# Moving the V-row matmuls and the tile closings eight slots forward in a gather-bound expert layer

## The chip, the cores and the metric

The kernel runs on one core of a Trainium2 chip, in one launch. The metric is the device time of one execution in microseconds. Each engine of the core (TensorE, here PE, with its weight loads PEld; VectorE, DVE; ScalarE, ACT; GpSimd, POOL; SyncE, SP) works off its own instruction list in order and waits for others at semaphores. POOL issues the indirect DMAs, SP the plain ones.

## What is computed

One inference step of a two-layer decoder trunk over 512 prompt tokens and 64 sample tokens (8 sequences of 8). Layer 0 has latent attention (the sample tokens read a paged cache of 4096 positions), layer 1 sliding-window attention. Each is followed by the same kind of expert layer, PEER, in which every token picks 8 x 16 = 128 of 16,384 experts, and each expert is one row of a table U and one row of a table V, 1024 floats each:

```python
def peer(h, w_q, sub_keys, u_tab, v_tab):
    q = (xt @ w_q).reshape(n, PEER_HEADS, 2, PEER_HALF)
    s = jnp.einsum('nhpd,hpkd->nhpk', q, sub_keys)
    s_top, i_top = lax.top_k(s, PEER_TOPK)
    ...            # 16 x 16 sums of the two halves, the best 16 of them
    gates = jax.nn.softmax(best_s, axis=-1)
    ...
        u = u_tab[e_b]
        act = jax.nn.gelu(jnp.einsum('td,thkd->thk', x_b, u))
        return jnp.einsum('thk,thkd->td', g_b * act, v_tab[e_b])
```

All values are float32. For 576 tokens and 128 experts each, the U and V rows of one layer are 604 MB, and both layers together 1208 MB of the 1391 MB that the program moves.

## The kernel before

The program runs in stages: modulation vectors, latent attention of the prompt, expert layer 0, window attention, expert layer 1, final norm. The change lies in `peer_rows` (from L1409), which does the gathers of both expert layers and is written once for both.

**Tiles and slots.** The tokens are four tiles of 128 prompt tokens and one of 64 sample tokens. The work of a layer is counted in 576 slots (`ALL`, L1417): 128 for each prompt tile and 64 for the sample tile. A U slot is one gather that brings, for each of 128 tokens, the U row of one of its experts (128 rows of 4 KB, 512 KB); `dot` (L1626) then multiplies it with the token vectors on DVE and sums along the row. A V slot is one gather that brings the 128 V rows of one token; `mix` multiplies them on PE with that token's 128 coefficients (L1993) into the token's row of an accumulator in two PSUM banks. Four slots are a group (`RG`), so there are 144 groups of each kind. A group is spoken of by its number: U 62, V 28, mix 28.

**Ring and order of the gathers.** All gathers go through a ring of 16 buffers. POOL (from L1578) issues U groups 0 to 33 alone, then U group g+34 and V group g in turn, then the last V groups alone. A U buffer comes free with its dot, a V buffer with the mix of its group. With 16 buffers taken in turn this means that while the two kinds alternate, the gathers of U group g wait for the dots of group g-2, and the gathers of V group g wait until mix g-2 is through.

**Order within an engine.** DVE, ACT and PE each run a loop over a step number `now` from 0 to `END` that says in which order the engine's own instructions stand; nothing ties the engines to the same `now` but the semaphores. On DVE, step `now` holds dot `now`. On PE, mix g stands at `now` = 136 + `MIX_AT` + 4g, on ACT the copy that fills its weight tile (L1866) four steps earlier. In layer 0 the cached attention of the sample tokens is woven into the same loops (`latent_steps`): 72 parts of four steps, 16 steps to 21 slots, so that they last to slot 383. Of one part, PE turns the keys of a stretch of cache (L2033, L2034), ACT copies them, PE makes the scores (L2042 to L2044), DVE takes the maximum and the bias (L1714, L1715), ACT the exponential (L1886), PE turns the probabilities (L2061), ACT copies them (L1897), PE multiplies with the cache (L2053) and DVE copies the result (L1724). Slots 384 to 492 of layer 0 hold the rest of that attention and the choice of experts for the sample tokens.

**Ends of tiles.** When the dots of tile t are done, DVE forms the last coefficients (L1634, step 128(t+1)+3) and PE turns them (`turn_coefs`, L2018, step 128(t+1)+4); the turned experts of the next tile come at L2008. When the last mix of tile t is through, DVE closes the tile (`add`, L1696 and L1699): it multiplies both accumulator banks with a gate and adds them to the residual. It stands at step 128(t+1) + 136 + `ADD_AT`. The first mix of tile t+1 clears the banks, so it waits for that closing.

Of the kernel before, what the change touches and what calls it, by code (L numbers as in the profile page):

```python
# [1228 lines left out]
def peer(nc, a, sbuf, sem, bank, x, ident, mod, mod_rows, stat, rstd, junk, layer, landed, psum, latent):  # L1229

    s = ExitStack()
    n_tiles = NT if latent is None else NTP
    h2 = sbuf(s, f"h2_{layer}", [P, NT, D])
    best = sbuf(s, f"best{layer}", [P, NT, 2 * PH, TOPK])
    key = sbuf(s, f"key{layer}", [P, NT, 2 * PH, TOPK])
    ranks = dict(cand=sbuf(s, f"cand{layer}", [P, TOPK, TOPK]), rest=sbuf(s, f"rest{layer}", [P, TOPK * TOPK]),
                 best=sbuf(s, f"head_best{layer}", [P, TOPK]), place=sbuf(s, f"head_place{layer}", [P, TOPK], U32),
                 all_best=sbuf(s, f"all_best{layer}", [P, HK]), all_places=sbuf(s, f"all_places{layer}", [P, HK], U32))
    if latent is not None:
        load_modulation(nc, sem, mod, mod_rows, 1, kinds=(0,))  # L1240
    hT = sbuf(s, f"hT_{layer}", [P, DC, NT * P]) if latent is None else None
    peer_keys(nc, a, sbuf, sem, bank, x, ident, mod, stat, rstd, junk, n_tiles, NTP if hT is None else FIRST, layer, h2, hT, best, key, ranks)
    peer_rows(nc, a, sbuf, sem, bank, x, ident, mod, junk, stat, layer, h2, hT, best, key, ranks, mod_rows, landed, psum, latent)
    s.close()
# [164 lines left out]
def peer_rows(nc, a, sbuf, sem, bank, x, ident, mod, junk, stat, layer, h2, hT_all, best, key, ranks, mod_rows, landed, psum, latent=None):  # L1409
# [7 lines left out]
    ALL = NTP * HK + PAIRED  # L1417
    GROUPS = ALL // RG
    LAG = HK // RG + 2
    MIX_AT, ADD_AT = 10, 8  # L1420
    END = ALL + LAG * RG + MIX_AT + 1
    ST = NTP * HK - HK
    row_buf = [sbuf(s, tag + f"rows{i}", [P, D]) for i in range(RING)]
# [826 lines left out]
```

How the kernel before makes its waits and increments, by code:

```python
    def step(self, ins):  # L75
        ins.then_inc(self.done, 1)
        self.n += 1
        self.eng.wait_ge(self.done, self.base + self.n)
# [5 lines left out]
    def end(self, per):  # L85
        assert self.n == per, (self.n, per)
        self.eng.wait_ge(self.done, self.base + self.n)
# [2 lines left out]
def wait_apart(eng, sem, value, settled):  # L91
    if isinstance(value, int):
        eng.wait_ge(sem, value)
        return
    value = eng.to_reg(value)
    eng.wait_ge(*settled)
    eng.wait_ge(sem, value)
# [86 lines left out]
        @block.sync  # L186
        def _(sp):
            sp.dma_start(c9[0:1, :], a["c_prompt"]).then_inc(c_in, 16)
            sp.dma_start(c9[1:DB + 1, :], a["c_sample"]).then_inc(c_in, 16)
            sp.dma_start(ident[:], a["k_ident"]).then_inc(c_in, 16)
            sp.dma_start(x[:, 0:NTP, :], a["x_prompt"].rearrange("b (t p) d -> p (b t) d", p=P)).then_inc(loaded, 16)
            for half in range(2):
                sp.dma_start(x[half * NS:(half + 1) * NS, NTP, :], a["x_sample"].rearrange("b t d -> (b t) d")).then_inc(loaded, 16)
            sp.wait_ge(loaded, 48)
# [1 line left out]
        @block.scalar  # L196
        def _(act):
            act.wait_ge(c_in, 48)
            nc.scalar.activation(e9[:], c9[:], ACT.Exp, scale=-1.0).then_inc(e_done, 1)
            act.wait_ge(cT_ps, 1)
            nc.scalar.copy(cT[:], bank[0][:, 0:DC * (DB + 1)].rearrange("p (c n) -> p c n", c=DC)).then_inc(cT_done, 1)
# [11 lines left out]
        @block.tensor  # L213
        def _(pe):
            pe.wait_ge(silu_done, 3)
            for c in range(DC):
```

## Time and profile before

| | us |
|---|---|
| median of three runs (lowest, highest) | 5077.88 (5067.76, 5083.65) |
| profiled execution, its own time | 5087.1 |
| span from first to last instruction in it | 5085.1 |
| PE busy / DVE busy / POOL busy in the span | 3085.6 / 2584.1 / 2417.4 |
| DMA over the span | 1390.8 MB, 274 GB/s |

The expert layer 0 lies between about 830 and 2790 us, the expert layer 1 between about 3460 and 5065 us. Busy shares over the whole span mix stages with different limits, so the rows below are taken stretch by stretch. The DMA share in a row of stretches is the mean busy share of the core's 16 DMA engines; it goes slightly above 1 where all of them are loaded.

### The profile page before, as it was taken

Reading aid. Unit: us, or ns where it says so; the run is one execution under the profiler, and the core shown is the slowest. Engines: PE = TensorE matmul, PEld = TensorE weight load, DVE = VectorE, ACT = ScalarE, POOL = GpSimd, SP = SyncE. Lnnn points to the kernel's source line nnn. Section 1 sums busy time; section 2 is a strip of 40 time slices with the busy share of each in tenths; the row PEclk is TensorE's granted clock in tenths of the full one; section 3 lists DMA queues with packets and bytes.
Section 4 is the critical chain, followed back from the end, with each engine's and each line's share of the span. In section 5 each row is a group of like instructions: output and inputs, shape, how many; then the busy total and the mean of one; then the engine's idle time right before and its main releaser. Section 6 shows DMA issues by size and latency. Waiting matters only on the chain. (4 is left out here: it accounts for less than half of the span.)

```text
span 5085.1 us, 39703 instructions
## 1 busy us (share of the span) xinstructions
PE 3085.6 (61%) x11123; PEld 1306.7 (26%) x11123; DVE 2584.1 (51%) x6341; ACT 575.0 (11%) x1597; POOL 2417.4 (48%) x2411
## 2 busy tenths in 40 slices
PE   2477885666655665454477777863355455466477
PEld 0135543332322232131011345452221011011011
DVE  1115357984554563466420255258987466565410
ACT  0012111231111111000000022010000000000000
POOL 0010002765656566766775000004467777677675
PEclk8689888887778877777689865776677868766789
DMA  9400024988889889998999200136799999999998
GB/s 344 167 6 0 33 68 146 348 301 291 326 326 334 320 327 347 341 360 313 378 409 360 77 5 10 46 101 255 278 383 409 402 384 409 379 409 409 380 409 346
DMA packets 528026, 1390.78 MB, mean 274 GB/s; under 512 B 84690, under 2 KB 195347, under 8 KB 526932
## 3 DMA queue, kind: packets, MB, share of 16 engines
q0 software_dynamic: 331776, 1208.11, 61.7%
q1 hardware_dynamic: 195652, 180.27, 11.2%
q8 instruction: 74, 1.21, 0.1%
q14 instruction: 92, 0.75, 0.0%
q10 hardware_dynamic: 432, 0.44, 0.0%
HBM read 1384.24 MB, written 6.09 MB: 273 GB/s over the span
## 5 line engine op out<-in xcount | busy, mean ns | idle before, releaser
L1993 PE MATMUL bank<-px_rows,px_weight 128*32 128x512 f32 x4608 | 1296.0, 765 | 669.9 <-DMA px_rows<-in_peer_v,px_experts_T 481.6
L1587 POOL DMA_INDIRECT px_rows<-in_peer_v,px_experts_T x1152 | 1176.2, 1021 | 675.6 <-PE bank L1993 345.5
L1587 POOL DMA_INDIRECT px_rows<-in_peer_u,px_experts x1152 | 1188.3, 1031 | 482.0 <-issue 308.3
L1626 DVE SCALAR_TENSOR_TENSOR px_rows<-px_rows,h 128x1024 f32<-128x1024 f32 x576 | 693.9, 1223 | 686.6 <-DMA px_rows<-in_peer_u,px_experts 678.7
L1626 DVE SCALAR_TENSOR_TENSOR px_rows<-px_rows,bank 128x1024 f32<-128x1024 f32 x576 | 691.4, 1220 | 462.2 <-DMA px_rows<-in_peer_u,px_experts 445.5
L1993 PEld LDWEIGHTS bank<-px_rows,px_weight 128*32 128x32 f32 x4608 | 243.0, 128 | 1655.8 <-issue 812.3
L2053 PE MATMUL bank<-px_room 128*128 128x256 f32 x512 | 152.5, 449 | 88.2 <-DVE px_room L1724 88.2
L2061 PE MATMUL bank<-ident,px_room 128*128 128x128 f32 x256 | 55.5, 355 | 206.8 <-ACT px_room L1886 206.8
L1866 ACT COPY px_weight<-px_coef_T 128x4 f32<-128x4 f32 x256 | 49.1, 197 | 1045.5 <-PE bank L1993 1045.4
L2053 PEld LDWEIGHTS bank<-px_room 128*128 128x128 f32 x512 | 107.7, 221 | 153.1 <-issue 137.6
L1592 POOL MEMSET px_weight<- 128x252 f32 x4 | 1.1, 308 | 288.9 <-POOLq L1293 288.9
L2042 PE MATMUL bank<-px_room,qlT 128*128 128x512 f32 x128 | 84.2, 744 | 82.6 <-ACT px_room L1882 82.6
L1886 ACT ACTIVATE px_room<-bank,px_bias 128x512 f32<-128x512 f32 (+1 forms) x72 | 46.5, 646 | 671.6 <-DVE px_bias L1715 671.4
L1015 POOL COPY wt_qs<-qkv 128x1024 f32 x4 | 4.2, 1039 | 241.7 <-POOLq L1058 143.4
L2033 PE MATMUL bank<-ident,px_room 128*128 128x128 f32 x512 | 115.7, 329 | 0.0
L1385 PE MATMUL bank<-pk_hT,pk_w 128*128 128x512 f32 x256 | 115.3, 604 | 0.0
L272 PE MATMUL bank<-mr_w,cT 128*9 128x512 f32 x384 | 55.2, 739 | 95.9 <-DMA mr_w<-in_w_mod 95.9
L995 PE MATMUL bank<-sp_w,sp_hT 128*128 128x512 f32 x240 | 106.6, 605 | 5.9 <-DVE qkv L962 5.1
L1696 DVE TENSOR_TENSOR junk<-bank,mod_prompt 128x512 f32<-128x512 f32 x16 | 10.3, 683 | 195.3 <-PE bank L1993 195.3
L2131 PE MATMUL bank<-hT,px_kw 128*128 128x384 f32 x256 | 104.2, 569 | 0.0
L1309 POOL TENSOR_TENSOR pk_rms_inv<-pk_squares,stat 128x4 f32<-128x4 f32 (+1 forms) x2 | 0.4, 196 | 217.7 <-ACT junk L1320 217.7
L2061 PEld LDWEIGHTS bank<-ident,px_room 128*128 128x128 f32 x256 | 36.3, 177 | 238.1 <-ACT px_room L1886 237.6
(379 smaller groups left out, 4142.1 us busy)
## 6 DMA issues: line engine op xcount, KB each, us to landing
mr_w<-in_w_mod SPq DMA_DIRECT2D x24, 2048.0 KB, 20.0
px_room<-in_cache_mla_ckv SPq DMA_DIRECT2D x256, 128.0 KB, 4.9
px_rows<-in_peer_u,px_experts POOLq DMA_INDIRECT x1152, 7.7
px_rows<-in_peer_v,px_experts_T POOLq DMA_INDIRECT x1152, 8.5
pk_w<-in_peer_w_q SPq DMA_DIRECT2D x32, 512.0 KB, 3.8
px_room<-in_peer_w_q SPq DMA_DIRECT2D x16, 512.0 KB, 16.0
px_kw<-in_peer_w_q SPq DMA_DIRECT2D x16, 512.0 KB, 7.4
mod_prompt<-mod_rows SPq DMA_DIRECT2D x4, 1536.0 KB, 6.1
```

The costliest lines, as they stand in the source:

```text
L272: last = pe.matmul(bank[STRIPS * (r % 2) + j][strip(j), :], cT[:, c, :], w[r % 2][j][:, c, :], start=(c == 0), stop=(c == DC - 1))
L995: last = pe.matmul(bank[2 + n][:], hT[:, c, :], w[:, c, n * 512:(n + 1) * 512], start=(c == 0), stop=(c == DC - 1))
L1385: last = pe.matmul(wide[:, 0:F], w[p][:, c, :], hT[:, c, 0:F], start=(c == 0), stop=(c == DC - 1))
L1587: pool.indirect_dma_start(row_buf[n % RING][:], None, table, offset(ap=row_numbers, axis=0)).then_inc(landed[n % RING], 16)
L1626: nc.vector.scalar_tensor_tensor(out=u[:], in0=u[:], scalar=1.0, in1=h, op0=ALU.mult, op1=ALU.mult, accum_out=dots[:, t % 2, slot % HK:slo ...
L1866: nc.scalar.copy(weight[g % WB][:, :, STRIP - 1], columns[:, :, first // RG]).then_inc(S_w, 1)
L1993: last = pe.matmul(bank[half][strip * STRIP:(strip + 1) * STRIP, :], weight[g % WB][:, i, STRIP - 1 - column:2 * STRIP - 1 - column], row_ ...
L2033: pe.transpose(bank[2 + c][:, j * P:(j + 1) * P], page[:, j, c * P:(c + 1) * P], ident[:])
L2042: pe.matmul(out, qlT[:, 0, b, :], k0, start=True, stop=False)
L2053: last = pe.matmul(bank[7][:, 0:KL], probsT[:, j * P:(j + 1) * P], page[:, j, 0:KL], start=(j == 0), stop=(j == GP - 1))
L2061: last = pe.transpose(bank[6][:, j * P:(j + 1) * P], probs[:, j * P:(j + 1) * P], ident[:])
L2131: last = pe.matmul(bank[6][:, 0:LATER * P], kw[i % 2][:, c, :], hT_all[:, c, FIRST * P:NT * P], start=(c == 0), stop=(c == DC - 1))
```

## The change

Two numbers in `peer_rows` change. `MIX_AT` goes from 10 to 2: on PE every mix, and on ACT every weight copy, stands eight slots (two groups) further forward among the instructions of its engine. `ADD_AT` goes from 8 to 0: on DVE every closing but the last stands eight dots further forward. `END` follows `MIX_AT` and only sets where the loops stop. POOL and SP keep their order, and no instruction is added or taken out.

```diff
     LAG = HK // RG + 2
-    MIX_AT, ADD_AT = 10, 8
+    MIX_AT, ADD_AT = 2, 0
     END = ALL + LAG * RG + MIX_AT + 1
```

On PE, in layer 0 where the first mixes stand among the attention's steps (L2043, L2044 scores; L2053 product with the cache; L2063 turning of a part's probabilities; L1993 one mix):

```order
 L2043 MATMUL bank<-ckvTS,qlT 128x64
 L2044 MATMUL bank<-kpeT,qpT 128x64
+L1993 MATMUL bank<-px_rows,px_weight 32x512 x8
 L2053 MATMUL bank<-px_room 128x256 x4
 L2063 MATMUL bank<-ident,px_room 64x128
```

Mix 0 now stands ahead of this product and this turning, which it followed before.

On PE, a few rows further on (L2033, L2034 turning of keys; L2042, L2043 scores of the next part):

```order
 L2033 MATMUL bank<-ident,px_room 128x128 x2
 L2034 MATMUL bank<-ident,px_room 32x128
+L1993 MATMUL bank<-px_rows,px_weight 32x512 x8
 L2042 MATMUL bank<-px_room,qlT 128x512
 L2043 MATMUL bank<-px_room,qlT 128x512
```

Mix 1 stands between the turning of the keys and the scores; from here on every place that held mix g holds mix g+2.

On DVE, in layer 1 at the closing of the third prompt tile (L1626 dots, L1634 coefficients, L1696 and L1699 the closing):

```order
 L1626 SCALAR_TENSOR_TENSOR px_rows,px_dots<-px_rows,bank 128x1024 x32
 L1634 TENSOR_TENSOR px_dots<-px_dots,px_e 128x32
-L1626 SCALAR_TENSOR_TENSOR px_rows,px_dots<-px_rows,bank 128x1024 x13
+L1626 SCALAR_TENSOR_TENSOR px_rows,px_dots<-px_rows,bank 128x1024 x5
 L1696 TENSOR_TENSOR junk<-bank,mod_prompt 128x512 x2
 L1699 TENSOR_TENSOR x<-x,junk 128x1024
-L1626 SCALAR_TENSOR_TENSOR px_rows,px_dots<-px_rows,bank 128x1024 x19
+L1626 SCALAR_TENSOR_TENSOR px_rows,px_dots<-px_rows,bank 128x1024 x27
 L1634 TENSOR_TENSOR px_dots<-px_dots,px_e 64x32 x2
 L1626 SCALAR_TENSOR_TENSOR px_rows,px_dots<-px_rows,bank 128x1024 x28
```

The closing follows the fifth dot after the coefficients and not the thirteenth.

## Rows read from the trace of the kernel before

**Rows 1.** Stretches: length, busy time of each engine, granted clock, DMA share, GB/s.

```profile
core 0: us, PE busy (x) PEld busy (x) DVE busy (x) ACT busy (x) POOL busy (x), PEclk, DMA share, GB/s
1100.00:1950.00 850.00, 524.70 (x2267) 256.10 (x2265) 464.61 (x926) 156.04 (x362) 520.68 (x480) 0.77 0.89 323
2050.00:2100.00 50.00, 24.09 (x80) 4.32 (x80) 21.80 (x35) 1.54 (x5) 29.62 (x27) 0.71 0.83 307
2300.00:2400.00 100.00, 38.81 (x166) 8.66 (x158) 63.06 (x130) 5.23 (x17) 71.59 (x59) 0.71 0.82 294
2450.00:2500.00 50.00, 19.02 (x70) 3.59 (x71) 21.89 (x35) 0.79 (x4) 32.18 (x34) 0.67 0.87 337
...
4100.00:4350.00 250.00, 145.23 (x386) 27.38 (x385) 157.62 (x295) 7.78 (x31) 189.98 (x197) 0.78 1.03 409
...
4700.00:4800.00 100.00, 40.56 (x145) 7.58 (x143) 46.50 (x76) 3.33 (x15) 65.28 (x70) 0.70 0.95 372
```

**Rows 2.** Waits of POOL from 1100 to 1950 us: total, times, longest.

```profile
POOL px_rows L1587 <- PE bank L1993: 193.3, 37, 11.4
POOL px_rows L1587 <- issue: 135.0, 442, 0.5
POOL px_rows L1587 <- DVE px_rows L1626: 1.3, 1, 1.3
```

**Rows 3.** Waits of PE from 1100 to 1950 us, longest first.

```profile
PE bank L2061 <- ACT px_room L1886: 173.9, 34, 10.9
PE bank L2053 <- DVE px_room L1724: 76.1, 15, 9.1
```

**Rows 4.** Timeline from 1498 us: start, length, engine, line, idle before and its end.

```profile
1499.64 1.11 PE L2061 MATMUL bank<-ident,px_room 128*128 128x128 f32 x4 [6.05 <-ACT px_room L1886]
...
1507.92 1.12 PE L2044 MATMUL bank<-px_room,qpT 32*128 32x512 f32 x2
...
1515.72 0.94 POOL L1587 DMA_INDIRECT px_rows<-in_peer_u,px_experts  x1 [0.32 <-issue]
...
1519.00 1.23 DVE L1626 SCALAR_TENSOR_TENSOR px_rows<-px_rows,h 128x1024 f32<-128x1024 f32 x1 [8.22 <-DMA px_rows<-in_peer_u,px_experts]
1520.15 0.69 DVE L1714 TENSOR_REDUCE px_ntop<-bank 128x1 f32<-128x512 f32 x1
...
1521.89 1.11 PE L2061 MATMUL bank<-ident,px_room 128*128 128x128 f32 x4 [10.93 <-ACT px_room L1886]
...
1522.93 3.22 PE L1993 MATMUL bank<-px_rows,px_weight 128*32 128x512 f32 x16
...
1526.47 0.94 POOL L1587 DMA_INDIRECT px_rows<-in_peer_v,px_experts_T  x1 [9.81 <-PE bank L1993]
...
1531.15 1.12 PE L2044 MATMUL bank<-px_room,qpT 32*128 32x512 f32 x2
```

**Rows 5.** Timeline of PE: mix 0 and mix 60 of layer 0.

```profile
1141.85 2.79 PE L1993 MATMUL bank<-px_rows,px_weight 128*32 128x512 f32 x12
...
1995.92 2.26 PE L1993 MATMUL bank<-px_rows,px_weight 128*32 128x512 f32 x16
```

**Rows 6.** The page's DMA issues: count, KB each, median us to landing.

```profile
px_rows<-in_peer_v,px_experts_T POOLq DMA_INDIRECT x1152, 8.5
```

**Rows 7.** Timeline from 4700 us, the end of layer 1's third tile.

```profile
4719.02 0.47 PE L2018 MATMUL bank<-ident,px_dots 128*128 128x128 f32 x1 [14.29 <-DVE px_dots L1634]
...
4723.37 0.93 POOL L1587 DMA_INDIRECT px_rows<-in_peer_v,px_experts_T  x1 [5.01 <-PE bank L1993]
...
4755.92 1.22 DVE L1626 SCALAR_TENSOR_TENSOR px_rows<-px_rows,bank 128x1024 f32<-128x1024 f32 x1 [5.19 <-DMA px_rows<-in_peer_u,px_experts]
...
4758.38 1.23 DVE L1699 TENSOR_TENSOR x<-x,junk 128x1024 f32<-128x1024 f32 x1
...
4758.40 5.12 PE L1993 MATMUL bank<-px_rows,px_weight 128*32 128x512 f32 x32 [22.70 <-DVE junk L1696]
4762.12 0.93 POOL L1587 DMA_INDIRECT px_rows<-in_peer_v,px_experts_T  x1 [9.24 <-PE bank L1993]
```

**Rows 8.** Timeline of PE, then of POOL, around the sample tokens' expert numbers.

```profile
2358.39 0.37 PE L2008 MATMUL bank<-ident,px_ijf 64*128 64x64 f32 x1 [29.28 <-DVE px_experts L1675]
...
2362.48 0.94 POOL L1587 DMA_INDIRECT px_rows<-in_peer_v,px_experts_T  x1 [8.89 <-PE bank L1993]
```

## The prediction

> **What bounds the kernel now.** I first read the stretches [rows 1], to see where the DMA engines have time left. From 4100 to 4350 us they are at a share of 1.03 and 409 GB/s: there nothing but bytes counts. From 1100 to 1950 us, where layer 0 weaves the cached attention into the gathers, they stand at 0.89, though POOL has 604 MB of rows to fetch in this layer and no other work. Three short stretches of layer 0 stand at 0.82 to 0.87, and in layer 1 three of 100 us each at 0.95 (the last is shown; 4000 to 4100 and 4350 to 4450 us read alike). These are the places where an order of instructions can be worth something.
>
> Then the waits of POOL in the long stretch [rows 2]: 193.3 us in 37 waits for a mix on PE to free V buffers, 1.3 us for DVE's dots; the 135 us of "issue" are 0.3 us before each of 442 gathers. So the ring is held up by V buffers. Third, the waits of PE there [rows 3]: it waits 173.9 us for probabilities from ACT and 76.1 us for a copy from DVE, and its list holds no wait for V rows. The rows have landed and PE has not come to them.
>
> The timeline shows the circle [rows 4]. POOL issues the last gather of U 62 at 1515.72 and stops: V 28 needs mix 26. On PE mix 26 stands behind L2061, whose input hangs on a maximum that DVE takes between two dots of U 62. The first of these rows land at 1519.00, the maximum is at 1520.15, L2061 at 1521.89, mix 26 at 1522.93, and POOL goes on at 1526.47 after 9.81 us. Thus the mix that frees the ring waits for a dot whose row is the newest one asked for: the queue has run dry by then. Mix 0 to mix 60 take from 1141.85 to 1995.92 us [rows 5], 14.23 us a group.
>
> At the end of a tile in layer 1 there are two holds [rows 7]. PE stands 14.29 us at L2018 for the last coefficients, with mixes of the old tile behind it, and POOL waits 5.01 us for one of them. Then the first mix of the new tile waits 22.70 us for DVE's closing, which stands behind a dot at 4755.92, and POOL waits 9.24 us for that.
>
> **The change part by part.** No instruction comes or goes, so all costs are waits that move.
>
> *Mixes two groups forward, long stretch.* The place that held mix 26 holds mix 28. V 30 then needs a PE place that hangs on U 62, not U 64: two groups of gathers, about 10 us of POOL at 1.24 us each [rows 4], lie between as slack. That is as long as the wait that goes (9.81), so POOL's 193.3 us should nearly vanish. What is late next are the DMA engines: from 0.89 to 1.03 is 850 x 0.14 / 1.03 = 115 us, the upper bound. In groups, 14.23 becomes 12.3.
>
> The price is that PE now comes to a mix before its rows. In the same rows: without its stop POOL would issue V 28 from 1516.96 on, the last gather at about 1520.7; with a median landing of 8.5 us [rows 6] the last row is there at 1529.2. PE reaches the place at 1522.93 and would be through after 3.22 us, at 1526.15; it is held some 3 us. Behind it stand keys, scores and probabilities of the attention, and DVE's dots wait behind its maxima. What does a part of the attention need? From L2061 to the end of the next scores 9.40 us (1499.64 to 1509.04) or 10.38 us (1521.89 to 1532.27), one mix included, and from the maximum to L2061 1.74 us: 11.1 to 12.1 us. A part spans 21/16 groups, so a third of a mix more: about 13.1 us. With 3.2 us of waiting in each of 1.31 mixes it is 17.3 us a part or 13.2 us a group, if all of it lies in that loop: 60 x (14.23 - 13.2) = 62 us gained. If none of it does, since PE already stands 250 us in this stretch waiting for ACT and DVE [rows 3], it is the 115 us. I take 85, near the middle; 12.8 us a group.
>
> The Trainium skill (TensorE: Matmul & The Clock Gate, Part 2: What happens when you issue a matmul) says that only weight loads are pulled ahead and matmuls stay in program order, which speaks against this change: a mix without its rows stops the attention behind it. By that rule alone the sum has no more than the 62 us here, and the slower case below is its extreme.
>
> *The same move at the ends of tiles and at L2008.* At L2018 one mix of the old tile stands behind the turn and not three, so POOL has two groups (some 20 us at the saturated pace) before it needs that mix, more than the 14.29 us of the hold. At L2008 PE stands 29.28 us for expert numbers and POOL waits 8.89 us behind it [rows 8]; the two mixes that were behind now go before. There DVE itself is busy (63 of 100 us [rows 1]), and U gathers wait for its dots, so I take half of 100 x 0.21 / 1.03 = 20 us: 10.
>
> *Closings eight dots forward.* The closing follows the fifth dot after the last coefficients. Its tile's last mix has to be through by then, or DVE waits and dots queue behind it; the mixes moved by the same eight slots, so the distance is kept. The new tile's first mix then waits for its rows and not for DVE: the 22.70 us go, with the 9.24 us of POOL. In layer 1 the ends of tiles are worth 3 x 100 x 0.08 / 1.03 = 23 us, of which I take 22; the DMA queue refills in a few gathers. In layer 0 the stretches from 2050 and 2450 us have room for 50 x 0.20 / 1.03 = 10 and 50 x 0.16 / 1.03 = 8 us; I take 8 and 7. If a closing did have to wait, its cover is the 5.19 us that DVE idles before a dot there [rows 7].
>
> *Weight copies on ACT* move with the mixes, 0.2 us each on an engine that is busy 156 of 850 us [rows 1]: nothing.
>
> The sum: 85 + 10 + 22 + 8 + 7 = 132 us. The profiled execution took 5087.1 us, which would become 4955; the median of the runs, 5077.9, is 9.2 us lower, and the prediction stands on it: 4946 us. The ceiling of all terms is 115 + 20 + 23 + 10 + 8 = 176 us, or 4902.
>
> One more rule bears on the ceiling. The Trainium skill (DMA: Bandwidth & Descriptors, Specifications) gives about 358 GB/s of HBM to a core; by it the long stretch, at 323 GB/s, could win 850 x (1 - 323/358) = 83 us and layer 1's tile ends nothing. The rows at 409 GB/s disagree, so the measurement decides.
>
> **Rivals.**
> - *The DMA engines fill up everywhere.* For it: POOL's waits (193 us) exceed what the shares allow (115), and PE is busy only 525 of 850 us. Against: the 3 us holds at mixes. It gives the ceiling, about 4902.
> - *The attention sets the pace.* PE's holds replace POOL's: the pace stays near 14 us a group, and only the ends of tiles and L2008 gain, 47 us, with up to 40 more: 4990 to 5031, say 5011. For it: parts already chain PE, ACT and DVE. Against: today's loop of 11 to 12 us stands against 14.23 x 21/16 = 18.7 us that a part takes.
> - *Slower: V rows stop the attention.* One mechanism, at each of 60 mixes from 1142 to 1996 us. A part has 18.7 - 13.1 = 5.6 us to spare, 4.3 us a mix. If a mix holds PE a whole landing, 8.5 us, the excess is 60 x 4.2 = 252 us, less 47: about 5283. It decides from 4.3 + 47/60 = 5.1 us a mix on. Against it: when the attention is late, PE comes to the next mix later too, while POOL has gone on, so the holds shrink by themselves.
> - *No change.* POOL's wait passes from V to U buffers, since U gathers need dots. For it: DVE waits for U rows in rows 4 and would be late itself. Against: POOL waited 1.3 us on dots in 850 [rows 2]. Then all stays at 5078.
>
> **How the numbers follow.** The forecast, with gains from 95 to 165 us (4913 to 4983), has 0.57; the ceiling 0.12; attention as pace 0.20; no change 0.04; slower 0.07. A measurement of this kernel tells about 0.3% (15 us) from nothing. Faster than that are the first three, 0.89; within it 0.04; slower 0.07. The range of 8 in 10 goes from 4885, a little under the ceiling because the lowest run before was 10 us under the median, to 5025, which leaves out the slower case, no change, and the worst of the third.
>
> **What would show it.** Right: POOL's wait for PE from the first mix to slot 384 falls from 193 us to under 50; the DMA share there rises above 0.98; a wait of L1993 for V rows appears on PE, 2 to 4 us a group; mix 0 to mix 60 take some 770 us; the holds of 22.70 and 9.24 us at tile ends are gone and layer 1's shares of 0.95 read 1.02 or more. Wrong: L1993 waits over 5 us a mix with the attention later than before; POOL waiting for DVE's dots instead; a DMA share that stays at 0.9.

## The result, and the profile after

The changed kernel takes 4882.45 us (median of 4 runs, 4877.07 to 4884.45), the kernel before 5080.18 in the same comparison: a ratio of 0.9613, interval 0.9595 to 0.9632, a gain of 198 us. I had forecast 132 and had called 176 the ceiling. The direction was right and the gain too small by a third; the time lies 2.6 us under the range.

The profiled executions, 5087.1 and 4884.45 us, differ by 202.7 us. Mixes are the marks between stages; mix 0 and mix 60 of layer 0 are those of [rows 5].

| stretch | before | after | gained | forecast |
|---|---|---|---|---|
| up to mix 0 of layer 0 | 1141.8 | 1127.5 | 14.3 | not named |
| mix 0 to mix 60, attention woven in | 854.1 | 697.4 | 156.7 | 85 |
| mix 60 to the last mix of layer 0 | 784.2 | 774.3 | 9.9 | 25 |
| from there to layer 1's last mix | 2283.2 | 2261.4 | 21.8 | 22 |

The woven stretch gained 71.7 us more than its term, about the whole miss; the 14.3 us that no term named and the 15.1 us too few behind mix 60 happen to cancel. Stretches of the kernel after, with the columns of [rows 1]:

```profile
1100.00:1950.00 850.00, 660.75 (x2576) 253.25 (x2574) 528.54 (x1038) 167.54 (x398) 648.15 (x567) 0.94 1.03 386
1128.00:1825.00 697.00, 559.54 (x2218) 218.27 (x2211) 453.23 (x909) 146.77 (x348) 544.45 (x476) 0.96 1.03 390
2129.00:2229.00 100.00, 54.44 (x188) 14.49 (x188) 76.55 (x171) 5.06 (x21) 79.89 (x67) 0.81 0.96 351
4500.00:4600.00 100.00, 53.74 (x150) 9.10 (x149) 51.41 (x84) 3.74 (x15) 73.86 (x79) 0.84 1.03 409
```

The 850 us of [rows 1] that held 480 gathers hold 567, and the DMA share went from 0.89 to 1.03, where I had put the bound. The third row holds the sample tokens' expert numbers, which read 0.82 before; the last is a tile's end in layer 1, which read 0.95.

Waits of POOL (the answer to [rows 2]) and of PE (to [rows 3]) from 1128 to 1825 us; total, times, longest:

```profile
POOL px_rows L1587 <- issue: 138.2, 453, 0.3
POOL px_rows L1587 <- DVE px_rows L1626: 10.3, 6, 3.8
POOL px_rows L1587 <- PE bank L1993: 7.8, 17, 1.5
```

```profile
PE bank L1993 <- DMA px_rows<-in_peer_v,px_experts_T: 78.4, 125, 4.6
PE bank L2042 <- ACT px_room L1882: 45.1, 27, 2.3
PE bank L2061 <- ACT px_room L1886: 9.5, 5, 3.6
```

POOL's 193.3 us for PE are 7.8. PE now waits at the mixes for rows and no longer for probabilities. What is left on POOL is its own work. Its gathers in this stretch (busy us and mean ns, then the idle time before them):

```profile
L1587 POOL DMA_INDIRECT px_rows<-in_peer_v,px_experts_T x239 | 278.7, 1166 | 79.0 <-issue 67.4 <-PE bank L1993 7.8 <-DVE px_rows L1626 3.8
L1587 POOL DMA_INDIRECT px_rows<-in_peer_u,px_experts x237 | 268.4, 1132 | 77.3 <-issue 70.8 <-DVE px_rows L1626 6.5
```

Busy 544.5 and pauses 138.2 make 682.7 of 697 us. POOL issues gathers without a stop, and eight of them take the 11.62 us of a group. Why a gather takes 1.15 us here, when those of [rows 4] took 0.94, the timeline shows (start, length, engine, line):

```profile
1500.91 0.94 POOL L1587 DMA_INDIRECT px_rows<-in_peer_v,px_experts_T  x1 [0.30 <-issue]
...
1502.10 1.21 DVE L1626 SCALAR_TENSOR_TENSOR px_rows<-px_rows,h 128x1024 f32<-128x1024 f32 x1
1502.16 1.97 POOL L1587 DMA_INDIRECT px_rows<-in_peer_v,px_experts_T  x1 [0.31 <-issue]
...
1505.69 1.22 DVE L1626 SCALAR_TENSOR_TENSOR px_rows<-px_rows,h 128x1024 f32<-128x1024 f32 x1 [0.89 <-DMA px_rows<-in_peer_u,px_experts]
...
1505.91 1.81 POOL L1587 DMA_INDIRECT px_rows<-in_peer_u,px_experts  x1 [0.30 <-issue]
```

A gather that starts inside a dot ends some 0.8 us after that dot's end (0.81 in the median of 219 such gathers): 1502.16 + 1.97 = 1504.13 against 1503.31, 1505.91 + 1.81 = 1507.72 against 1506.91. One that starts ahead of a dot takes 0.94. Over the stretch, 221 of the gathers meet a dot more than any other DVE work and take 1.29 us in the mean; those beside no DVE work take 0.94.

In layer 1 the dot reads the token vector from a PSUM bank. This is its tile end after the change, the answer to [rows 7]:

```profile
4542.05 1.28 DVE L1696 TENSOR_TENSOR junk<-bank,mod_prompt 128x512 f32<-128x512 f32 x2
...
4545.65 1.22 DVE L1626 SCALAR_TENSOR_TENSOR px_rows<-px_rows,bank 128x1024 f32<-128x1024 f32 x1
4545.80 0.94 POOL L1587 DMA_INDIRECT px_rows<-in_peer_v,px_experts_T  x1 [0.30 <-issue]
4546.13 5.67 PE L1993 MATMUL bank<-px_rows,px_weight 128*32 128x512 f32 x16 [4.56 <-DMA px_rows<-in_peer_v,px_experts_T]
...
4546.80 1.22 DVE L1626 SCALAR_TENSOR_TENSOR px_rows<-px_rows,bank 128x1024 f32<-128x1024 f32 x1
4547.05 0.94 POOL L1587 DMA_INDIRECT px_rows<-in_peer_u,px_experts  x1 [0.31 <-DVE px_rows L1626]
```

Two things are seen. Gathers that start inside a dot take 0.94 us there (so do 235 such gathers between 3552 and 4175 us, in the mean). And the closing at 4542.05 is ahead of the new tile's first mix, which waits 4.56 us for rows and no longer 22.70 for DVE.

The theory that this and the first experiments led to: **the woven stretch costs POOL's own time plus what holds POOL up.** The change took the second part away, and the first, not the DMA engines, is what is left. The rivals: the DMA engines at 1.03 (my prediction), the attention chain, and TensorE's granted clock, which rose from 0.77 to 0.94.

### The profile page after: what moved, and what is told of

It is laid out like the page before. It is cut to its first block and busy times, and to the rows that moved or that the text cites. A ratio compares the mean times of both kernels' runs of the same rounds, so it can differ in the third digit from the quotient of the medians.

```text
span 4882.4 us, 39703 instructions
## 1 busy us (share of the span) xinstructions
PE 3202.4 (66%) x11123; PEld 1277.8 (26%) x11123; DVE 2582.4 (53%) x6341; ACT 578.7 (12%) x1597; POOL 2446.8 (50%) x2411
## 5 line engine op out<-in xcount | busy, mean ns | idle before, releaser
L1993 PE MATMUL bank<-px_rows,px_weight 128*32 128x512 f32 x4608 | 1490.4, 709 | 786.9 <-DMA px_rows<-in_peer_v,px_experts_T 778.4
L1587 POOL DMA_INDIRECT px_rows<-in_peer_u,px_experts x1152 | 1218.6, 1058 | 512.1 <-issue 322.3
L1587 POOL DMA_INDIRECT px_rows<-in_peer_v,px_experts_T x1152 | 1175.6, 1020 | 412.7 <-issue 312.4
L1626 DVE SCALAR_TENSOR_TENSOR px_rows<-px_rows,bank 128x1024 f32<-128x1024 f32 x576 | 691.3, 1220 | 441.0 <-DMA px_rows<-in_peer_u,px_experts 424.3
L1626 DVE SCALAR_TENSOR_TENSOR px_rows<-px_rows,h 128x1024 f32<-128x1024 f32 x576 | 689.8, 1223 | 323.3 <-DMA px_rows<-in_peer_u,px_experts 316.0
L1993 PEld LDWEIGHTS bank<-px_rows,px_weight 128*32 128x32 f32 x4608 | 263.5, 119 | 1956.2 <-issue 1023.4
L2053 PE MATMUL bank<-px_room 128*128 128x256 f32 x512 | 132.4, 403 | 12.1 <-DVE px_room L1724 12.1
L1714 DVE TENSOR_REDUCE px_ntop<-bank 128x1 f32<-128x512 f32 (+1 forms) x72 | 45.9, 638 | 164.9 <-PE bank L2044 164.5
L2042 PE MATMUL bank<-px_room,qlT 128*128 128x512 f32 x128 | 78.2, 695 | 82.4 <-ACT px_room L1882 82.4
L1696 DVE TENSOR_TENSOR junk<-bank,mod_prompt 128x512 f32<-128x512 f32 x16 | 10.3, 684 | 195.2 <-PE bank L1993 195.1
L2053 PEld LDWEIGHTS bank<-px_room 128*128 128x128 f32 x512 | 94.9, 195 | 70.2 <-issue 59.0
L2125 PE MATMUL bank<-px_kskT,px_kqT 128*128 128x128 f32 x96 | 21.6, 383 | 113.2 <-ACT px_ksc L1970 112.5
L2033 PE MATMUL bank<-ident,px_room 128*128 128x128 f32 x512 | 95.7, 289 | 0.0
## 6 DMA issues: line engine op xcount, KB each, us to landing
px_rows<-in_peer_v,px_experts_T POOLq DMA_INDIRECT x1152, 12.8
```

What stands on the lines that cost most here:

```text
L1587: pool.indirect_dma_start(row_buf[n % RING][:], None, table, offset(ap=row_numbers, axis=0)).then_inc(landed[n % RING], 16)
L1626: nc.vector.scalar_tensor_tensor(out=u[:], in0=u[:], scalar=1.0, in1=h, op0=ALU.mult, op1=ALU.mult, accum_out=dots[:, t % 2, slot % HK:slo ...
L1714: kd.step(nc.vector.tensor_reduce(ntop[:, b % 2, g:g + 1], src, AX_X, ALU.max, negate=True))
L1993: last = pe.matmul(bank[half][strip * STRIP:(strip + 1) * STRIP, :], weight[g % WB][:, i, STRIP - 1 - column:2 * STRIP - 1 - column], row_ ...
L2033: pe.transpose(bank[2 + c][:, j * P:(j + 1) * P], page[:, j, c * P:(c + 1) * P], ident[:])
L2042: pe.matmul(out, qlT[:, 0, b, :], k0, start=True, stop=False)
```

## The experiments

Ratios are to the kernel before, run beside each. "Stretch" is mix 0 to mix 60 of layer 0 in the profiled execution. Edits add lines, so L1993 reads L1994 to L1998 and L1587 L1588 in some.

**One layer at a time.** In layer 0 alone, and in layer 1 alone:

```
-    MIX_AT, ADD_AT = 2, 0
+    MIX_AT, ADD_AT = (10, 8) if latent is None else (2, 0)    # layer 0 alone
+    MIX_AT, ADD_AT = (2, 0) if latent is None else (10, 8)    # layer 1 alone
```

> Mixes and closings forward in layer 0 alone (layer 1 as before). Theory (each layer gains by itself, the woven attention stretch carries nearly all): 181 us off, ratio about 0.964; mix 0 to mix 60 of layer 0 in some 697 us against 854, DMA share there 1.03; layer 1 keeps its three stretches at a share of 0.95. Rival (the gain of layer 0 needs layer 1's order too, or part of the 198 us is one of the run): under 165 us off.

> Mixes and closings forward in layer 1 alone. Theory: the three ends of tiles there, 22 us off (15 to 28), ratio about 0.9957, and layer 0 unchanged at 14.2 us a group. Rival (the ends of tiles are hidden by the DMA queue): under 8 us off.

Layer 0 alone: 4908.3 us, ratio 0.9663 (0.9644 to 0.9682), 173 us gained by the medians, stretch 700.0. Layer 1 alone: 5052.3 us, 0.9946 (0.9932 to 0.9960), 29 us. The parts add up to 3.91% against 3.87% for the whole, so they are independent as far as the intervals tell, and the excess over the forecast is layer 0's.

**Fewer bytes.** From the fifth stretch of cache pages on, 7/8 of each page load is left out, in the kernel before and in the one after:

```
+                    some = P if m < KR else 16
-   sp.dma_start(kv[slot][:, j, 0:KL], ...)
+   sp.dma_start(kv[slot][0:some, j, 0:KL], ...[0:some])       # the second load of a page likewise
```

> The kernel before, with 7/8 of each cache page load left out from the fifth stretch of pages on (the sample tokens' attention reads stale rows). In the woven stretch the page loads take 9.9% of the DMA engines' time, some 84 us. Theory (before the change the pace is set by mixes that stand behind the newest dot, not by the DMA engines): mix 0 to mix 60 stays within 30 us of 854, the DMA share falls from 0.89 to about 0.82. Rival (the DMA engines set the pace already): mix 0 to mix 60 shortens by 60 us or more.

> The changed kernel with the same 7/8 of page loads left out. Theory (after the change the DMA engines set the pace of the woven stretch): mix 0 to mix 60 shortens from 697 us to 625 to 645, at a share of 1.02 or more and near 409 GB/s; the program by 50 to 75 us. Rival (the attention's chain over PE, ACT and DVE sets the pace, 11.6 us a group): mix 0 to mix 60 stays above 680 us, and the DMA share falls to 0.93.

Before: 5059.25 us, 0.9962 (0.9949 to 0.9974), stretch 825.8 against 854.1 (847.5 in the run with layer 1 alone, whose layer 0 is as before). That is 22 to 28 us shorter, barely within the 30 that I had allowed: POOL's waits for PE are 169.9 us there and not 193.3, so before the change bytes still counted for a little. After: 4876.97 us, 0.9601 (0.9583 to 0.9618), stretch 694.1 against 697.4. This is the second kernel's stretch:

```profile
1119.00:1813.00 694.00, 554.76 (x2217) 218.18 (x2214) 453.15 (x909) 146.72 (x348) 549.10 (x476) 0.96 0.98 363
```

The engines moved 7% less per microsecond, and the time stayed. So the 16 DMA engines do not set the pace after the change, though their share read 1.03. My theory at that point, that they do, fell here.

**Half the way, and further.** The change moves mixes and closings 8 slots forward. One kernel moves them 4, the other 12, with ACT's weight copies left at the change's place:

```
-    MIX_AT, ADD_AT = 2, 0
+    MIX_AT, ADD_AT = 6, 4       # half the way
+    MIX_AT, ADD_AT = -2, -4     # further
```

> Half the move: mixes and weight copies four slots forward and not eight, closings four. Theory (slack of the ring: one group of gathers between a newest dot and the buffers that it holds up, where POOL waited 5 to 10 us): POOL still waits for mixes, some 60 to 100 us in the woven stretch; mix 0 to mix 60 between 740 and 800 us; the program 90 to 150 us under before. Rival (the holds at mixes cost as much as the ring's slack brings, so a place between is best): more than 198 us under before.

> Mixes and closings four slots further forward than in the change (numbers -2 and -4), the weight copies on ACT where the change has them. Theory (POOL's wait for mixes is gone already, 31 us in layer 0; PE only stands longer at mixes whose rows are not there): no gain, mix 0 to mix 60 of layer 0 from 697 to 715 or more, the program 0 to 60 us above the changed kernel (ratio to before 0.961 to 0.973). Rival (more slack helps further): a ratio under 0.957.

Half the way gives 4887.05 us, 0.9627 (0.9609 to 0.9646), stretch 690.2: all of the gain, where I expected a part. Further gives 4964.16, 0.9778 (0.9759 to 0.9797), stretch 765.5: 82 us slower than the change, more than I expected. First the waits half the way, then further:

```profile
POOL px_rows L1587 <- issue: 140.9, 462, 0.3
POOL px_rows L1587 <- PE bank L1993: 11.8, 9, 4.6
...
PE bank L1993 <- DMA px_rows<-in_peer_v,px_experts_T: 12.8, 27, 2.9
```

```profile
POOL px_rows L1587 <- DVE px_rows L1626: 83.1, 33, 6.0
...
PE bank L1993 <- DMA px_rows<-in_peer_v,px_experts_T: 105.7, 122, 6.6
...
DVE px_ntop L1714 <- PE bank L2044: 263.7, 36, 12.9
```

Half the way POOL is already free, and PE waits for V rows only 12.8 us, not 78.4: those holds are free of charge after the change. Further on they are not. PE is held at the mixes, DVE waits 264 us for scores, dots stand behind its maxima, and POOL waits 83 us for dots. That is the mechanism of my slower rival, met within four slots beyond the change.

**The clock.** Twenty more turns of the identity per part on PE, in the kernel before, ahead of its wait for probabilities:

```
+                    for _ in range(20):
+                        pe.transpose(bank[6][:, 0:P], ident[:], ident[:])
```

> The kernel before, with 20 transposes of the identity matrix added on PE ahead of its wait for each part's probabilities (same results). It keeps PE busy in holds that it has anyway. Theory (the order of mixes makes the gain; the granted clock, 0.76 before and 0.96 after in the woven stretch, only follows): the clock there rises over 0.88, and mix 0 to mix 60 stays at 854 us, give or take 35. Rival (the gain came from PE's clock, which halves the attention's work on PE): mix 0 to mix 60 falls to 790 us or less.

```profile
1156.00:2002.00 846.00, 589.91 (x3084) 341.84 (x3082) 451.37 (x888) 145.26 (x341) 529.16 (x480) 0.83 0.90 325
```

5086.69 us, 1.0015 (1.0003 to 1.0026), stretch 846.0. A granted clock of 0.83 in place of 0.76 gains nothing. I had expected the clock to rise over 0.88 by this, and the added work could hide a small gain. The half move helps out; the kernel before, then half the way:

```profile
1142.00:1996.00 854.00, 506.91 (x2206) 243.79 (x2206) 449.84 (x888) 145.18 (x341) 517.97 (x480) 0.76 0.89 321
...
1134.00:1824.00 690.00, 489.35 (x2199) 220.00 (x2192) 449.06 (x894) 147.02 (x346) 537.61 (x471) 0.88 1.03 390
```

Half the way has the whole gain at 0.88, so what the change has above that, 0.96, is worth nothing here. The higher clock came with the denser work; that a rise from 0.83 to 0.88 alone would bring nothing is not shown.

**A shorter attention chain.** By then I took the attention's chain for the pace. On top of the cut page loads, half of the key turns and two of three key copies are left out after the first part:

```
+                    if n == 0:                                    # round two of the three copies on ACT
-                        for c in range(2):
+                        for c in range(2) if m == 0 or j == 0 else ():
```

> The changed kernel with 7/8 of the page loads left out, as in the run before, and in addition the attention's key step cut short: 6 of 12 key transposes on PE and two of three key copies on ACT left out after the first part (the sample tokens' scores use stale keys). About 2 us less in the chain of a part, which takes 15.2 us. Theory (with the DMA engines relieved, the attention's chain over PE, ACT and DVE sets the pace, 11.6 us a group): mix 0 to mix 60 falls from 694 to 600 to 650 us. Rival (the pace is set by gathers, landings and mixes without the attention): it stays above 675 us.

4885.26 us, 0.9623 (0.9602 to 0.9644), stretch 700.6 against 694.1 without that cut. The chain does not set the pace either. PE now comes to the mixes earlier and waits longer there, at next to no cost:

```profile
PE bank L1995 <- DMA px_rows<-in_peer_v,px_experts_T: 113.6, 142, 5.2
```

**The gather's own length.** Dots over 256 of 1024 columns in layer 0's first 352 slots, after the change (with cut page loads) and before it (page loads whole); and, after the change, a scaling with a sum in the dot's place, which reads one SBUF operand:

```
+   n = 256 if latent is not None and slot < 352 else D
-   nc.vector.scalar_tensor_tensor(out=u[:], in0=u[:], scalar=1.0, in1=h, ...)
+   nc.vector.scalar_tensor_tensor(out=u[:, 0:n], in0=u[:, 0:n], scalar=1.0, in1=h[:, 0:n], ...)
```
```
+   if latent is not None and slot < 352:
+       nc.vector.tensor_scalar(u[:], u[:], 1e-3, None, ALU.mult, ALU.add, accum_out=dots[...])
```

> The kernel after with 7 of 8 parts of the page loads left out as in the run before it, and with each dot product of layer 0's first 352 slots over 256 of the 1024 columns: the output lacks those. Theory POOL (the woven stretch of the kernel after is set by POOL's own issue of gathers, 1.148 us plus 0.305 us between two, and the mean is that long because a gather that meets a dot takes 1.293 us, against 0.936 us beside no VectorE work): the gather's mean falls to 0.95 to 1.03 us, the stretch from mix 0 to mix 60 from 694 us (the same kernel with whole dots) to 600 to 650 us, with the pause between two gathers still near 0.3 us. Theory DMA (the 16 engines set it, share 0.98 there): the bytes are the same, so 685 to 700 us. Theory chain (attention or mixes set it): VectorE is freer, but its dots were done ahead; 670 to 700 us.

> The kernel before with the same cut dots in layer 0's first 352 slots and nothing else changed: the output lacks the other columns' products. Theory POOL: there the wait for the buffers that PE holds sets the stretch (193 us of POOL's waits), so a shorter gather is for the most part swallowed by a longer wait: from 854 us to 800 to 850 us, POOL's wait for PE 200 to 300 us. If the length of a gather set the pace before the change too, it would fall by the same 50 to 90 us as in the kernel after, with the waits near 193 us.

> The kernel after with 7 of 8 parts of the page loads left out, and in layer 0's first 352 slots each dot product replaced by a scaling with a sum, which reads one SBUF operand and not two: the product with the other vector is missing. It tells what in the dot stretches a gather. If it is the second SBUF operand: gathers' mean 0.95 to 1.03 us though VectorE is busy for as long as before (if its instruction takes about 1.2 us), and the stretch 600 to 650 us. If any VectorE work on SBUF of that length does it: mean 1.12 to 1.16 us and 685 to 700 us. If the instruction is itself shorter than the dot, something between, and the mean of the gathers that meet it tells.

Short dots after the change: 4797.47 us, 0.9444 (0.9428 to 0.9460), stretch 648.3 against 694.1 with whole ones. One operand: 4836.51 us, 0.9523 (0.9507 to 0.9539), stretch 651.7. The page-cut kernel with whole dots, then the one with one operand, its scaling on DVE, and a piece of its timeline:

```profile
L1588 POOL DMA_INDIRECT px_rows<-in_peer_v,px_experts_T x239 | 280.7, 1174 | 73.9 <-issue 68.6 <-PE bank L1994 4.0 <-DVE px_rows L1627 1.3
```

```profile
L1588 POOL DMA_INDIRECT px_rows<-in_peer_v,px_experts_T x239 | 238.3, 997 | 88.5 <-issue 65.5 <-PE bank L1997 18.0 <-DVE px_rows L1628 5.0
...
L1628 DVE TENSOR_SCALAR_CACHE_REDUCE px_rows<-px_rows 128x1024 f32<-128x1024 f32 x217 | 256.7, 1214 | 47.9 <-DMA px_rows<-in_peer_u,px_experts 47.1
```

```profile
1504.15 1.22 DVE L1628 TENSOR_SCALAR_CACHE_REDUCE px_rows<-px_rows 128x1024 f32<-128x1024 f32 x1
1505.12 0.94 POOL L1588 DMA_INDIRECT px_rows<-in_peer_v,px_experts_T  x1 [0.30 <-issue]
1505.29 1.22 DVE L1628 TENSOR_SCALAR_CACHE_REDUCE px_rows<-px_rows 128x1024 f32<-128x1024 f32 x1
1506.36 0.94 POOL L1588 DMA_INDIRECT px_rows<-in_peer_u,px_experts  x1 [0.30 <-issue]
```

DVE is busy for as long as with dots (1214 ns against 1221), and no gather is stretched by it: the 233 that meet the scaling more than other work take 0.94 us in the mean. The second SBUF operand is what stretches a gather, and the stretch falls with the gathers by 42 us. One came out at the top of its bracket and the other 2 us above it, because other holds take over part (POOL's waits for PE and DVE rise from 5 to 57 us in the one with one operand).

Before the change the short dots gain 61 us in all: 5017.18 us, 0.9877 (0.9860 to 0.9893), stretch 817.7. POOL's waits there, and the stretch:

```profile
POOL px_rows L1587 <- PE bank L1994: 194.0, 39, 10.8
POOL px_rows L1587 <- issue: 127.8, 419, 0.5
...
1121.00:1939.00 818.00, 497.43 (x2207) 241.49 (x2210) 291.36 (x888) 145.64 (x342) 479.13 (x480) 0.78 0.92 337
```

I had expected the wait to swallow the shorter gathers for the most part. The stretch came within what I had put for that, but the wait did not grow: it stayed at 194, POOL's busy time fell by 39 us (518.0 to 479.1), and the stretch by 36. POOL's own time and its holds stand one after the other. They are a sum, not two bounds of which the longer counts.

**More work on POOL.** Five small memsets a group, in 54 groups of layer 0 (I had counted 78 beforehand), after the change:

```
+   if latent is not None and LAG <= g < 88:
+       for i in range(5):
+           pool.wait_ge(S_zero, WB + 5 * (g - LAG) + i)
+           nc.gpsimd.memset(spare[:], 0.0).then_inc(S_zero, 1)
```

> The kernel after with five small memsets (128x64) on POOL in each of some 78 groups of layer 0, each waiting for the one before; nothing of the result changes. Theory POOL: the time that they take on POOL appears whole: by the memset of 128x252 at 308 ns, 0.1 to 0.3 us each with its wait, 0.5 to 1.5 us a group, so the stretch from mix 0 to mix 60 grows from 697 us by 30 to 90 us, and by 0.9 to 1.1 of what its rows show for them. Theory DMA, or any other limit off POOL: POOL has slack in its 138 us of pauses between gathers, the stretch grows by under 10 us.

```profile
L1588 POOL DMA_INDIRECT px_rows<-in_peer_v,px_experts_T x239 | 274.8, 1150 | 72.9 <-issue 68.9 <-PE bank L1998 4.0
L1588 POOL DMA_INDIRECT px_rows<-in_peer_u,px_experts x236 | 272.3, 1154 | 64.0 <-issue 56.2
L1606 POOL MEMSET px_spare<- 128x64 f32 x260 | 40.3, 155 | 11.9
```

4919.34 us, 0.9687 (0.9670 to 0.9703), 37 us slower than the change; stretch 734.5. The memsets take 40.3 + 11.9 = 52.2 us, and 37 of them appear, 0.71 and not the 0.9 that I expected: the idle time before gathers fell from 156 to 137 us, 14 of it the waits for PE and DVE. A limit off POOL would have shown under 10. POOL sets the pace of the woven stretch.

## Why the prediction was right in kind and wrong in size

**The step that failed** is "What is late next are the DMA engines: from 0.89 to 1.03 is 850 x 0.14 / 1.03 = 115 us, the upper bound." The size of the long stretch's term was taken from a share that is no measure of room. With the page loads cut the share fell to 0.98 and the time stayed; with one operand it read 1.02 in a stretch 42 us shorter. The share counts the time of packets, and that fell too: 854 x 0.89 = 760 us before, 697 x 1.03 = 718 after, for the same gathers. The rows on record held the right term. In [rows 1, 2] POOL is busy 520.68 us and pauses 135.0 of 850: 656 us is the floor for 480 gathers of unchanged length, and the gain has the order of the waits, 193 us. In the row that I took as the proof of saturation, 4100 to 4350 us, POOL's 189.98 us and 197 pauses of 0.3 us make 249 of 250: POOL had no time left there either. "There nothing but bytes counts" was never shown; which of the two it is in layer 1 no run tests, though one of them speaks for the engines (below). The Trainium skill (Perfetto Trace Analysis, What "DMA-bound" means) counts among the bounds under that name both the engines and the issuing engine's own stream of descriptors; the traces here agree that both have to be read.

Of the holds, 157 us came. With every wait clipped at mix 0 and mix 60, POOL's time before is 518.0 busy + 135.3 pauses + 200.8 waits for PE = 854.1 us (the 193.3 counts whole waits, by the gather that ends them), and after it is 544.9 + 138.2 + 7.8 for PE + 6.5 for dots = 697.4. So 187 us of waits went, and 27 came back as longer gathers, since more of them fall on dots (221, and 156 before), and 3 as pauses. With 157 in place of 85 my sum is 204, and 5087.1 - 204 = 4883 against 4884.45 measured; that it fits so closely is luck, for it lacks the 14.3 us before mix 0 and has 15.1 too many behind mix 60.

**The hold that goes**: right. POOL's wait for PE is 7.8 us (under 50 forecast) and the share above 0.98. The two groups of slack were more than needed: one group, four slots, does.

**The price at the mixes**: the holds exist, 78.4 us in 125 waits, 1.3 us a group, where I forecast 2 to 4; but they cost nothing. I let half of them count, since I took the attention loop for one that sets the pace. The half move and the shortened chain show that it doesn't. Priced at nothing they would have made the forecast 162 us, still short by 36 for the bound above. The rule of the Trainium skill that I weighed (TensorE: Matmul & The Clock Gate, Part 2: What happens when you issue a matmul), that matmuls stay in program order, agrees with the kernel that goes further, where PE stands 105.7 us at the mixes and DVE waits 263.7 us for scores; its price is simply not yet reached in the change.

**L2008 and layer 0's tile ends**: 25 forecast, 9.9 came. L2008 waits 8.28 us, not 29.28 [rows 8], and the gather beside it does not wait for it:

```profile
2194.18 0.37 PE L2008 MATMUL bank<-ident,px_ijf 64*128 64x64 f32 x1 [8.28 <-DVE px_experts L1675]
```
```profile
2194.15 1.23 DVE L1626 SCALAR_TENSOR_TENSOR px_rows<-px_rows,h 128x1024 f32<-128x1024 f32 x1
...
2194.21 1.99 POOL L1587 DMA_INDIRECT px_rows<-in_peer_u,px_experts  x1 [0.30 <-issue]
```

But gathers are stretched here too, this one by the dot: 35 of those from 2129 to 2229 us meet dots and take 1.31 us in the mean, and the few beside DVE's choice of experts (L1660, L1661) up to 2.6. So POOL is full again at a share of 0.96 (67 gathers, 79.89 us busy and 20 of pauses in 100 us). The same mis-sized term; this part is read from the trace and not tested by itself.

**Layer 1**: 22 forecast, 21.8 in the trace, 20 to 35 by the interval of the run with it alone. Both holds are gone. The kernel that goes half the way still has part of the closing's hold, here at its third tile:

```profile
4555.46 6.25 PE L1993 MATMUL bank<-px_rows,px_weight 128*32 128x512 f32 x22 [11.57 <-DVE junk L1696]
...
4559.40 0.94 POOL L1587 DMA_INDIRECT px_rows<-in_peer_v,px_experts_T  x1 [5.41 <-PE bank L1993]
```

With such a stop of POOL at each of three tiles (5.5, 5.7 and 5.4 us), its layer 1 takes 1086.7 us from mix 1 to mix 106, the changed kernel's 1087.2, and 1110.9 before. So stops of that size cost nothing in layer 1, unlike POOL's time in the woven stretch. The size says the same: in the three rows of the tile ends before the change POOL waits 16.7, 14.7 and 14.9 us for PE, 46 in all, and 22 came, as the share had said. Both speak for the DMA engines as the limit there, at 408 GB/s after the change, but no run tests it, so the hit may be luck.

**The rivals.** "The DMA engines fill up" came nearest in time, and by the wrong mechanism. The attention as the pace, the slower case and no change are excluded at this place. A ring of more buffers, which would have tested the hold from the other side, was not tried.

No version here that does all of the work beats the change: half the way is 4887.05, the change 4882.45, which the measurement does not tell apart. The next gain would be a dot in layer 0 with one operand outside SBUF, by my estimate some 42 us in the woven stretch, from the run with one operand and cut page loads; the PSUM banks are all in use there, and it was not tried.

## What to carry to other kernels

Add up, for the engine that issues the transfers, its busy time and the pauses between its instructions, and compare that with the stretch: what is missing is what holds cost, and what is there is about the floor once they are gone. Don't take the room from a share of the DMA engines alone; in the woven stretch a share of 1.03 stood beside a pace that POOL set. Where both are near full, as in layer 1, the sum on POOL promised twice what came, so work out both and look for a run that tells them apart. And a hold on an engine counts only where the bounding engine waits for it: 78 us of PE's waits were free here, and 114 with the shortened chain, while 106 us, four slots further, were not.

## What was not expected of the hardware

An indirect gather that starts while DVE is within a dot with two SBUF operands does not proceed until that has ended: 1.29 us in the mean and up to 1.99, against 0.94. With one operand in PSUM (layer 1), or with one operand only (the run above), it takes 0.94. The Trainium skill (SBUF — State Buffer, Who interferes with whom) says that a DVE instruction with two SBUF inputs contends with a GpSimd instruction that reads SBUF, and one with at most one input, outside certain faster modes, does not. The traces agree in both halves, with a gather as the GpSimd instruction; that it is the row numbers in SBUF which the gather reads is my reading, and no run here tells it.
